# Two-layer trunk on one Trainium2 core: the key search of blocks 4 and 5 one block at a time, the attention mask on VectorE, the low weights in pieces

### What does this kernel compute?

```python
def index_select(qi, wi, ki_all, pos_q, k_sel):
    dots = jax.nn.relu(jnp.einsum('nthd,nsd->nths', qi, ki_all))
    score = jnp.einsum('nth,nths->nts', wi, dots).astype(jnp.float32)
    ...
    _, idx = lax.top_k(score, k_sel)

def sparse_attend(q, ks, vs, idx, pos_q):
    logits = jnp.einsum('nthd,ntkhd->nthk', q, ks).astype(jnp.float32) * ATT_SCALE
    ...
    p = jax.nn.softmax(jnp.where(valid, logits, -jnp.inf), axis=-1).astype(q.dtype)

def conv_ffn(x, hist, w_up, conv_w, conv_b, w_down):
    hu = x @ w_up
    ext = jnp.concatenate([hist, hu], axis=1)
    hc = causal_dwconv(ext, conv_w) + conv_b
    y = (jax.nn.silu(hc[..., :D_FF]) * hc[..., D_FF:]) @ w_down
```

### What does the change do?

1. Search of blocks 4 and 5: before, one unit treats both blocks (one `max` of each, or one `match_replace` of each), three units a slab in slabs 2-7 and 16-29 and two in 30-31. After, a unit treats one block, block 4 first: 3, 3, 2, 2, 2 units in slabs 2-6, 4 in slabs 16-27, 5 in slabs 28-35, and 4, 5, 5, 5, 5, 4 in slabs 36-41.
2. Threshold steps of blocks 6 and 7: one a slab in slabs 16-35 (before: one or two by turns in 16-27), the last at slab 53 (before 48).
3. The first sample group's probabilities are turned two slabs later.
4. Attention of group GB begins two slabs later (B_FIRST counts half slabs).
5. The mask: the identity matmuls go; VectorE adds mask and logits, negates them and takes their row minimum in one instruction that writes the logits back; the exponential uses scale -1. This holds for all eight blocks, so in group GA's attention too.
6. In group GA's FFN of layer 1, hidden chunks 10-21 use tanh(x/2) on ScalarE and two VectorE operations in place of Silu and one.
7. GpSimd makes WL in pieces of two chunks (256 columns), four to a full slab.

```diff
-B_FIRST, B_PERIOD = 70, 4
+B_FIRST, B_PERIOD = 74, 4
-TOP45 = dict(zip(list(range(F1A + 2, F1A + 8)) + list(range(F1A + 16, F1A + 32)), [3] * 20 + [2] * 2))
+TOP45 = dict(zip(list(range(F1A + 2, F1A + 7)) + list(range(F1A + 16, F1A + 42)),
+                 [3, 3, 2, 2, 2] + [4] * 12 + [5] * 8 + [4, 5, 5, 5, 5, 4]))
-TOPS = (2, 3), (4, 5)
+TOPS = (2, 3), (4,), (5,)
...
-STEPS67 = dict(enumerate([(F1A + m, 1) for m in range(10, 16)]
-                         + [(F1A + m, end) for m in range(16, 28) for end in range(2) if end or m % 2]
-                         + [(F1A + m, 1) for m in range(28, 36)] + [(F1A + 36, 0), (F1A + 36, 1), (F1A + 37, 0)]
-                         + [(F1A + m, 1) for m in range(37, 48)] + [(F1A + 48, 0)]))
+STEPS67 = dict(enumerate([(F1A + m, 1) for m in range(10, 36)] + [(F1A + m, end) for m in (36, 37) for end in range(2)]
+                         + [(F1A + m, 1) for m in (38, 39, 40)] + [(F1A + 41, 0)] + [(F1A + m, 1) for m in range(41, 53)]
+                         + [(F1A + 53, 0)]))
...
-    return ([g for g in range(2) if a == (QUAD, 2 * SEQS - QUAD - 1)[g]], ...
+    return ([g for g in range(2) if a == (QUAD + 2, 2 * SEQS - QUAD - 1)[g]], ...
...
+GATE_TANH = BLOCKS[0] + BLOCKS[1]
...
                 for a in range(0, n, 512):
                     w = min(512, n - a)
                     for x in es:
                         half, c = slice(64 * (x % 2), 64 * (x % 2) + 64), x % 8 // 2
-                        pe.matmul(logits_of(x)[:, a:a + w], Q_[b // 4][half, c, q0:q0 + P], K[half, c, a:a + w],
-                                  start=True, stop=False)
-                    for x in es:
-                        mm = pe.matmul(logits_of(x)[:, a:a + w], identb[:, :], bias_of(b)[:, a:a + w], start=False, stop=True)
+                        mm = pe.matmul(logits_of(x)[:, a:a + w], Q_[b // 4][half, c, q0:q0 + P], K[half, c, a:a + w],
+                                       start=True, stop=True)
...
-                                act.activation(cv[0][:, 0:w], cv[0][:, 0:w], ACT.Silu).then_inc(silu_done, 1)
+                                if pz == 2 and c >= GATE_TANH:
+                                    act.wait_ge(h_lo, FC * pz + c)
+                                    act.activation(hfA[:, :], cv[0][:, 0:HALF], ACT.Tanh, scale=0.5).then_inc(silu_done, 1)
+                                else:
+                                    act.activation(cv[0][:, 0:w], cv[0][:, 0:w], ACT.Silu).then_inc(silu_done, 1)
...
-                act.activation(probs(e), logits_of(e), ACT.Exp, bias=nmx[:, j:j + 1], accum_out=psm[:, j:j + 1]).then_inc(aexp, 1)
+                act.activation(probs(e), logits_of(e), ACT.Exp, scale=-1.0, bias=nmx[:, j:j + 1], accum_out=psm[:, j:j + 1]).then_inc(aexp, 1)
...
-                    pool.tensor_tensor(WL[n % 3][:, 0:kc, :], RAW[n % 3][:, 0:kc, :], WH[n % 3][:, 0:kc, :].bitcast(F32),
-                                       ALU.subtract).then_inc(w_lo, 1)
+                    for k in range(0, kc, 2):
+                        rows = slice(k, k + 2)
+                        ins = pool.tensor_tensor(WL[n % 3][:, rows, :], RAW[n % 3][:, rows, :], WH[n % 3][:, rows, :].bitcast(F32),
+                                                 ALU.subtract)
+                    ins.then_inc(w_lo, 1)
...
+                if pz == 2 and c >= GATE_TANH:
+                    dve.wait_ge(conv_done, 2 * FC * pz + 2 * c + 4)
+                    dve.scalar_tensor_tensor(cv[1][:, 0:HALF], cv[0][:, 0:HALF], 0.5, cv[1][:, 0:HALF], ALU.mult,
+                                             ALU.mult).then_inc(gated, 1)
+                    dve.wait_ge(gated, c - GATE_TANH + 1)
+                    dve.wait_ge(silu_done, FC * pz + c + 1)
+                    dve.scalar_tensor_tensor(hf[:, :], hf[:, :], 1.0, cv[1][:, 0:HALF], ALU.add, ALU.mult).then_inc(hmul, 1)
+                    return
...
             def best(u):
                 r, second = u // 2, u % 2
                 blocks = TOPS[r // BEST]
...
+                before = tops[0] - len(blocks)
                 for x, b in enumerate(blocks):
                     if u % (2 * BEST):
-                        dve.wait_ge(top_, 2 * u - 1 + x)
+                        dve.wait_ge(top_, before + x + 1)
...
             def row_max(e):
                 j = e % 2
+                b = e // 8
+                if e == 0:
+                    dve.wait_ge(mb_early, 2)
+                if b >= 2 and e % 8 == 0:
+                    dve.wait_ge(mb_set, b - 1)
                 dve.wait_ge(lg, e + 1)
-                dve.tensor_reduce(nmx[:, j:j + 1], logits_of(e), AXX, ALU.max, negate=True).then_inc(amax, 1)
+                dve.tensor_tensor_reduce(logits_of(e), logits_of(e), bias_of(b), -1.0, -BARRED, ALU.add, ALU.min,
+                                         accum_out=nmx[:, j:j + 1]).then_inc(amax, 1)
```

More of the change, by code:

```diff
@@ L114 @@
 S_DOTS, S_FIRST = 4, 16
-B_FIRST, B_PERIOD = 70, 4
+B_FIRST, B_PERIOD = 74, 4
 TOPA = dict(zip(range(I1A + 16, F0C + 26), [2] * 32))
-TOP45 = dict(zip(list(range(F1A + 2, F1A + 8)) + list(range(F1A + 16, F1A + 32)), [3] * 20 + [2] * 2))
+TOP45 = dict(zip(list(range(F1A + 2, F1A + 7)) + list(range(F1A + 16, F1A + 42)),
+                 [3, 3, 2, 2, 2] + [4] * 12 + [5] * 8 + [4, 5, 5, 5, 5, 4]))
 BEST = TOPK_P // 8
-TOPS = (2, 3), (4, 5)
-assert sum(TOPA.values()) == sum(TOP45.values()) == 2 * BEST
+TOPS = (2, 3), (4,), (5,)
+assert sum(TOPA.values()) == 2 * BEST and sum(TOP45.values()) == 4 * BEST
 FIRST_KEY, MASKED = 35, 46
-STEPS67 = dict(enumerate([(F1A + m, 1) for m in range(10, 16)]
-                         + [(F1A + m, end) for m in range(16, 28) for end in range(2) if end or m % 2]
-                         + [(F1A + m, 1) for m in range(28, 36)] + [(F1A + 36, 0), (F1A + 36, 1), (F1A + 37, 0)]
-                         + [(F1A + m, 1) for m in range(37, 48)] + [(F1A + 48, 0)]))
+STEPS67 = dict(enumerate([(F1A + m, 1) for m in range(10, 36)] + [(F1A + m, end) for m in (36, 37) for end in range(2)]
+                         + [(F1A + m, 1) for m in (38, 39, 40)] + [(F1A + 41, 0)] + [(F1A + m, 1) for m in range(41, 53)]
+                         + [(F1A + 53, 0)]))
 STEP_AT = {point: k for k, point in STEPS67.items()}
@@ L173, in sample_at @@
     a = n - F1A - S_FIRST
-    return ([g for g in range(2) if a == (QUAD, 2 * SEQS - QUAD - 1)[g]], [a - SEQS] if SEQS <= a < 2 * SEQS else [],
+    return ([g for g in range(2) if a == (QUAD + 2, 2 * SEQS - QUAD - 1)[g]], [a - SEQS] if SEQS <= a < 2 * SEQS else [],
             [a] if 0 <= a < SEQS else [], [g for g in range(2) if a == QUAD * g + QUAD - 1])
@@ L335, in build @@
         HHA = [at(f"HHA{q}", [P, HALF], F32R, piece(x_off, q) if q < 4 else piece(xl_off, q - 4)) for q in range(NB)]
-        (csc, identb, m8a, m8b, nmx, psm, prc, rep, fpar1, carry1, carryP, tk), ie = region(
-            max(a_end, q_end), ("csc", [P, 4], F32), ("identb", [P, P], BF16), ("m8a", [P, 8], F32), ("m8b", [P, 8], F32),
+        (csc, m8a, m8b, nmx, psm, prc, rep, fpar1, carry1, carryP, tk), ie = region(
+            max(a_end, q_end), ("csc", [P, 4], F32), ("m8a", [P, 8], F32), ("m8b", [P, 8], F32),
             ("nmx", [P, 2], F32), ("psm", [P, 2], F32), ("prc", [P, 2], F32), ("rep", [NS, 2, P], BF16),
@@ L498, in build @@
                                      "rstd_spread", "mean_copied", "centred", "scaled", "out"))
+        gated = sem("ffn_gated")
         fpar_in, ext_hist, tap, conv_done, st_done, silu_done, hmul, h_hi, h_lo = (
@@ L516, in build @@
         cmm, c_hi, cevac = sem("c_multiplied"), sem("c_high"), sem("c_rest")
-        wi_out, wi_in, identb_in = sem("wi_rows_out"), sem("wi_rows_in"), sem("bf16_identity_in")
+        wi_out, wi_in = sem("wi_rows_out"), sem("wi_rows_in")
         sconst_in, rep_in, qib_zero, qib_set, pt_in = (
@@ L780, in weights_turn @@
                 f, bank = (24, 4) if gr == GA else (29, 7)
-                pe.wait_ge(ln_d, KD * (3 + 2 * gr))
+                if gr == GA:
+                    pe.wait_ge(ln_d, KD * 3)
                 pe.wait_ge(turn_evac, f + 2)
@@ L909, in logits @@
                 if e == 0:
-                    pe.wait_ge(identb_in, 16)
                     pe.wait_ge(roped, 15)
                     pe.wait_ge(cevac, 4)
-                    pe.wait_ge(mb_early, 2)
                 else:
                     pe.wait_ge(aexp, e)
-                if b >= 2 and e % 8 == 0:
-                    pe.wait_ge(mb_set, b - 1)
                 q0 = (b % 4) * P
@@ L1428, in beside @@
                     act.dma_start(io["o_vs"], VS[:, :]).then_inc(kv_out, 16)
-                if n == F1A + 52 and end:
+                if n == F1A + 55 and end:
                     act.wait_ge(mb_set, 6)
@@ L1526, in _ @@
             act.dma_start(csc[:, :], io["csc"]).then_inc(l1_in, 16)
-            act.dma_start(identb[:, :], io["identb"]).then_inc(identb_in, 16)
             for g in range(2):
@@ L2183, in sample_bias @@
```

(4 more changed lines are left out.)

### What did one profiled run look like?

One profiled execution on the slowest core, in us unless ns is written; L12 is line 12 of the kernel. 1 busy time (PEld: TensorE's weight loads), 2 busy tenths in 40 slices (PEclk: granted clock), 3 DMA queues, 4 the chain that ended last, 5 costly groups with the idle time before them and its releaser, 6 DMA issues.

```text
span 2728.5 us, 39835 instructions
## 1 busy us (share of the span) xinstructions
PE 2521.0 (92%) x15906; PEld 2205.4 (81%) x15926; DVE 1484.1 (54%) x2259; ACT 1244.5 (46%) x1981; POOL 1221.2 (45%) x1030
## 2 busy tenths in 40 slices
PE   8999999999999999999998986678999988999997
PEld 7999887888897788999977964456667677999997
DVE  2333675232584587734568378877643446553345
ACT  3111354343443434545443464566886734332333
POOL 2222565455455843434456574222323235444444
PEclk9999999999999999999998998888999998999998
DMA  3111222223213222222223322443122122222222
GB/s 136 39 48 48 88 82 93 93 87 106 93 63 107 85 70 70 78 71 71 90 80 131 104 80 76 147 151 105 62 62 87 49 94 93 78 87 92 86 91 80
DMA packets 97203, 235.47 MB, mean 86 GB/s; under 512 B 11578, under 2 KB 32602, under 8 KB 96634
## 3 DMA queue, kind: packets, MB, share of 16 engines
q1 hardware_dynamic: 85344, 210.95, 24.1%
q10 hardware_dynamic: 11674, 21.97, 2.3%
HBM read 219.43 MB, written 13.45 MB: 85 GB/s over the span
## 4 chain that ended last, share of the span: by engine, by line
PE 68%; DVE 17%; ACT 7%; issue 4%; DMA 2%; POOL 2%; ACTq 0%; DVEq 0%; POOLq 0%
PE PS L670 21%; PE PS L673 20%; PE PS L671 20%; DVE SC L2196 2%; DMA RAW<-in_slabs 2%; POOL WL L1573 1%; PE PS L923 1%; ACT WH L1094 1%; DVE cvB L1872 1%; DVE m8b L2198 1%; DVE cvA L1870 1%; DVE XL L1969 1%; PE PS L954 1%; DVE cvB L1870 1%; PE PS L842 1%
## 5 line engine op out<-in xcount | busy, mean ns | idle before, releaser
L1573 POOL TENSOR_TENSOR WL<-RAW,WH 128x1024 fp32r<-128x1024 f32 (+2 forms) x400 | 890.2, 2226 | 1410.4 <-ACT WH L1094 1410.0
L670 PE MATMUL PS<-XH,WH 128*128 128x272 f32 (+2 forms) x3312 | 1061.4, 331 | 49.4 <-POOL WL L1573 22.1
L671 PE MATMUL PS<-XL,WH 128*128 128x272 f32 (+2 forms) x3312 | 1044.1, 326 | 0.0
L673 PE MATMUL PS<-XH,WL 128*128 128x272 f32 (+2 forms) x3312 | 873.1, 326 | 0.0
L670 PEld LDWEIGHTS PS<-XH,WH 128*128 128x128 f32 x3312 | 629.6, 190 | 114.0 <-issue 35.8
L1094 ACT ACTIVATE WH<-RAW 128x1024 fp32r<-128x1024 f32 (+2 forms) x400 | 388.3, 971 | 639.9 <-DMA RAW<-in_slabs 613.8
L671 PEld LDWEIGHTS PS<-XL,WH 128*128 128x128 f32 x3312 | 629.5, 190 | 40.0 <-issue 1.0
L673 PEld LDWEIGHTS PS<-XH,WL 128*128 128x128 f32 x3312 | 560.2, 190 | 41.8
L670 PE MATMUL PS<-HH,WH 128*128 128x272 f32 (+1 forms) x880 | 263.9, 315 | 16.6 <-DVE HL L1990 14.3
L671 PE MATMUL PS<-HL,WH 128*128 128x272 f32 (+1 forms) x880 | 261.0, 311 | 0.0
L673 PE MATMUL PS<-HH,WL 128*128 128x272 f32 (+1 forms) x880 | 216.4, 311 | 0.0
(11 more groups left out here) (333 smaller groups left out, 3236.1 us busy)
## 6 DMA issues: line engine op xcount, KB each, us to landing
RAW<-in_slabs SPq DMA_DIRECT2D x272, 512.0 KB, 3.6
RAW<-in_slabs SPq DMA_DIRECT2D x96, 384.0 KB, 3.0
RAW<-in_slabs SPq DMA_DIRECT2D x32, 256.0 KB, 2.7
KP<-in_ck SPq DMA_DIRECT2D x16, 256.0 KB, 3.3
VP<-in_ck SPq DMA_DIRECT2D x16, 256.0 KB, 3.4
KP<-in_cv SPq DMA_DIRECT2D x16, 256.0 KB, 3.0
VP<-in_cv SPq DMA_DIRECT2D x16, 256.0 KB, 3.3
xb_rows<-spill ACTq DMA_DIRECT2D x8, 272.0 KB, 3.5
```

Source lines behind the costliest of these rows:

```text
L670: pe.matmul(o, WH[n % 3][:, k, :], hi(k)[:, c], start=first, stop=False)
L671: pe.matmul(o, WH[n % 3][:, k, :], lo(k)[:, c], start=False, stop=False)
L673: mm = pe.matmul(o, WL[n % 3][:, k, :], hi(k)[:, c], start=False, stop=last)
L1573: pool.tensor_tensor(WL[n % 3][:, 0:kc, :], RAW[n % 3][:, 0:kc, :], WH[n % 3][:, 0:kc, :].bitcast(F32), ALU.subtract).then_inc(w_lo, 1)
```

### How long did it take before?

| what | value |
|---|---|
| time, median of 3 runs | 2734.67 us (2732.61 to 2737.29) |
| profiled execution, its own time | 2730.25 us |
| span of its records | 2728.5 us |
| PE busy | 2521.0 us (92%) |
| DVE (VectorE) busy | 1484.1 us (54%) |
| ACT (ScalarE) busy | 1244.5 us (46%) |
| POOL (GpSimd) busy | 1221.2 us (45%) |
| mean granted clock of TensorE | 0.968 of full speed |

### What did the forecast say?

TensorE was taken as the limit over the whole span, VectorE in the first 32 slabs of group GA's layer 1 FFN. The sum 36 + 14 + 8 - 5 + 10 - 3 = 60 us saved gave 2676 us, range 2652 to 2704.

### Did it help?

Run time went down by 1.7%.

The changed kernel takes 2687.39 us (median, 2687.15 to 2693.29) where the kernel before takes 2735.98 us in the same comparison: a ratio of 0.9829, with a 95% interval from 0.9811 to 0.9846, so 48.6 us less. The profiled execution of the changed kernel is the slowest of its four, 2693.29 us (span 2691.6 us); in it the first half of group GA's first FFN (steps 36 to 73) took 198.5 us by the starts of its weight splits, where five of the eight profiles here show 190 to 193 and three, each the slowest of its four executions, 198.5 to 199.4. The changed kernel with 28 later searches left out, the same program up to there, took 192.6, so these 6 us belong to no part of the change; what makes them is not shown.

A forecast was written before the change was run, and what follows sets the result against it.

The forecast's parts named there:

- VectorE sets the pace in slabs 16-31: First 32 slabs of layer 1's FFN, group GA: VectorE limits at 10.6 us a slab, TensorE needs about 6.8.
- Slabs 16-27 were forecast to give 36 us: Layer 1's FFN of group GA: 7.5 us a slab expected, 12 x 3 = 36 us saved.
- three reasons given: Slabs 16-27: four searches instead of six, no second threshold step or stall, shorter held tap; some 4 us off VectorE's slab.
- Slabs 2-7 give 14 us, slabs 28-35 give 8: Same FFN: slabs 2-7, with 12 searches for 36, save about 14 us; slabs 28-35 about 8.
- Slabs 36-41 and later lose 5 us: Slabs 36-41 receive 28 searches and later slabs the postponed attention: 5 us lost.
- The mask matmuls give about 10 us: Mask matmuls leave a TensorE that is full there: 7.5 us for one shape, about 10 us with the others.
- Tanh is mostly off the path: ScalarE: tanh removes table loads, mostly off the path; no gain entered in the sum.
- Chains, pieces and the masked maximum cost 3 us: Shorter single-block chains, four piece starts per weight split and the longer masked maximum cost some 3 us.
- the way to a slower kernel that was named: Far slower masked maximum, and pieces delaying weight slabs half a microsecond where the ring is tight: about 2745 us; slower 0.04.

### Why the range held while several terms of the sum were wrong

The forecast was faster, 2676 us within 2652 to 2704; measured were 2687.39 us, 48.6 us less than before. Slabs below are those of layer 1's FFN of group GA, and stages are timed by the starts of ScalarE's weight splits. The outcome has three main causes, each measured by undoing it alone: the mask taken off TensorE (without it 13.6 us more), tanh in place of Silu in 12 hidden chunks (14.0 us more without it), and the spread schedule of searches and threshold steps (10.7 us more without it). The weight pieces (2.0) and a dropped wait (4.6) lie within the intervals. These five add to 44.9 us; parts undone singly need not add to the whole. The gain is therefore not mainly the schedule's, which had 53 of the 60 us of the sum.

- **VectorE sets the pace in slabs 16-31.** Right for slabs 16-27. There TensorE went from 25.5 to 27.5 busy of 40 us at a granted clock of 0.80 to 0.83 to 38.6 and more at 1.00, and two slabs from 21.3 to 14.2 us. Slabs 16-27 were forecast to give 36 us; between the changed kernel and the same with the old schedule they differ by 36.3 (122.7 against 86.4). One of the three reasons given, that weight pieces shorten the tap that a weight split holds, added next to nothing: with the old schedule and pieces these slabs took 122.7 us where they took 123.8 before. The tap fell from 1.80 to 0.88 us, but the two VectorE instructions behind it rose from 0.75 and 0.68 to 1.11 and 1.22.
- **Slabs 2-7 give 14 us, slabs 28-35 give 8.** Too much: about 6 (the taps of slabs 2 to 7 span 55.8 us with the old schedule put back and 49.4 without it) and 2.8 (58.3 against 55.5). In slabs 28-35, with five searches a slab, VectorE holds TensorE still: their last four take 25.5 us, 4.3 more than with the old schedule.
- **Slabs 36-41 and later lose 5 us.** This step failed. By the starts of the splits slabs 36-47 lose 30.5 us and slabs 48-75 another 3.6. No row was given for the 5 us. VectorE had room there before (busy 24.3 of 40 us from 1920 us on, then 19.5), but 28 searches now meet the three long threshold steps, which moved from slabs 36 and 37 to 40 and 41, and the attention's first pairs, and all of them stand in VectorE's program ahead of what TensorE waits for: one wait for the remainder of attended values took 12.3 us. With the 28 searches left out, the stage lost 16.6 us of its length, that wait fell to 3.7 us and the kernel took 2676.36 us. What is left of the 30.5 us is read from the traces, not isolated: 11.7 us stand at the searches of slabs 34 and 35. The schedule thus gained about 50 us in slabs 8-31 and returned about 38 behind them.
- **The mask matmuls give about 10 us.** Right in mechanism, for group GB, and near in size: 13.6 us, 3.2 of which are a wait for a mask that only the old form needs so early. In group GA's attention, which lost its mask matmuls as well, nothing was gained (399.1 us against 397.9 with them back). The mask's matmuls of all four shapes took 12.2 us from 1680 to 2150 us before. The masked maximum cost VectorE 1245 ns where the plain one cost 1217, and VectorE has room in slabs 48-75 (17.7 of 40 us busy).
- **Tanh is mostly off the path.** This step failed too. With Silu back the kernel took 14.0 us more, some 11 of them in slabs 36-75. The saved work is 22 table loads of 1283 ns, 28 us of ScalarE; its program has the copies of turned probabilities behind them, and from 1975 us on TensorE waited for those copies 9 times (9.5 us) with Silu and once (0.2 us) with tanh. In the kernel before it had waited 12 times, 12.6 us in all. ScalarE at 38.9 of 40 us busy there, beside a TensorE at 37, was the sign to be read.
- **Chains, pieces and the masked maximum cost 3 us.** The pieces came out even: whole splits gave 2689.34 us. So the way to a slower kernel that was named, a masked maximum far slower than the plain one (1245 ns against 1217) and pieces that delay every slab, did not come. The searches of one block alone cost more than thought: a `max` and a `match_replace` on 640 columns start 1.78 us apart from the next pair, on 768 columns 2.04, 3.82 us for a round of both blocks, where two blocks by turns took 3.32 us. Over 32 rounds that is an estimated 16 us more of VectorE (worked out from these starts).
- **Not in the sum.** Group GB's input projection got 11.2 us shorter, because pieces free VectorE's products from whole weight splits: the product that took 2514 ns took 1563. With whole splits alone put back, it took 2278 ns and that stage was 10.3 us longer.

The two failed steps stand against each other: the sum had about 29 us too little of loss in slabs 36-75 and 14 us too little of gain from tanh. The 13 us missing in slabs 2-7 and 28-35 and the 11 us of the input projection do so as well. That the total lay only 11 us off is luck.

### What carries over to other kernels?

Work that moves from a stage where one engine is full to a later one must be added to that engine's whole in-order program there, long steps and late consumers included; count per slab what stands ahead of each thing that TensorE waits for. A second engine that is nearly full beside TensorE deserves a price of its own: here 22 table loads ahead of small copies were worth as much as the rearrangement that the change is named for. Where a long GpSimd instruction holds one VectorE instruction, shorter pieces can free VectorE or only spread the hold over several instructions, and their added length is paid for elsewhere; all three have to be counted.

### What did the runs show of the hardware?

- A VectorE instruction on two SBUF tensors that meets a GpSimd weight split takes longer: the tap takes 0.75 us alone and 1.80 us in a whole split (1.85 with whole splits put back), and ends 0.55 us behind it (1790.93 and 1790.38 us in the kernel before); it takes 0.88 us with pieces, where the hold goes on in the next instructions. The rotation's product fell from 2514 to 1563 ns. `max` and `match_replace` ran beside the same splits at their usual length (0.82 and 0.81 us on 640 columns). The Trainium skill, "SBUF — State Buffer", section "Who interferes with whom", states that a VectorE instruction with two SBUF inputs contends with a GpSimd instruction that reads SBUF; the traces agree.
- A weight split of 1024 columns took 2.4 us whole; a piece of 256 has a median of 740 ns, and four that nothing held took 2.84 us together (from 1759.59 us on).
- From 1891 to 2143 us of the changed kernel, exponential and tanh ran by turns with no table load between them. Exponential and Silu need one: with tanh in 12 chunks the exponential's loads fell from 23 to 12, each 1283 ns. The Trainium skill, "ScalarE: Activation LUTs", section "Table sets: the hidden batching unit", puts exp and tanh in one set; the trace agrees.
- Adding a mask from SBUF, writing the logits back to PSUM and reducing them in one VectorE instruction costs 28 ns more on 1024 columns than reducing alone (1245 against 1217 ns), beside an accumulator's read of 140 ns that starts before the instruction has ended.
